# The transposes of x1 for the gate, moved from TensorE and ACT to one DMA transpose per tile

## Chip, cores and metric

The program runs on the 8 cores of one Trainium2 chip. Every core does the same work on its own batch row and on its own sixteen rows of the decoding batch (eight tokens each), and no core waits for another. The metric is the device time in microseconds (us) of the slowest core.

## What is computed

One layer of a hybrid decoder. With 1024 columns per row, in short:

```
h   = rms_norm(x);  z = h @ w_in                      # 3584 columns: su, sv, sg, q, k, v, rg
a   = silu(sg) * (gelu(su) * spatial_mix(layer_norm(gelu(sv))))
b   = silu(rg) * group_norm(retention(rotary(q), rotary(k), v))
x1  = x + rms_norm(concat(a, b) @ w_out)
y   = x1 + sigmoid(x1 @ w_gate) * (p @ w_ple)
```

The part that matters here is the last line: `x1 @ w_gate` is a product over the columns of x1, so TensorE needs x1 with its columns on the partitions, which is x1 transposed.

## The kernel before

Each core handles 17 tiles of 128 rows: 16 of the prompt, and one of the decoding batch, which stands at position 7 and also reads and writes retention states (`st`, `ss_out`). The weights are loaded once, through a ring of staging buffers, and cast to bf16. Four sets of buffers (`s_x`, `s_xt`, `s_qk`, ...; NSLOT = 4) serve the tiles in turn.

The order of TensorE's work is the order in which the program is written. Positions 0 to 3 go first, interleaved by hand with the arrival of the weights. From position 5 on a loop runs: in the step of position pos it does, on TensorE, `zq(pos)`, `gate` and `ple` of pos-2, `zk(pos)`, `mixtr(pos-1)`, `zv(pos)`, `out(pos-1)`, `zsv(pos)`, `qktr(pos)`, `zsu(pos)`, `scores(pos)`, `zsg(pos)`, `uo(pos)`, `zrg(pos)`, `x1tr(pos-1)`, `sgu(pos)`. All z steps are eight 128x512 matmuls (L627); `out` (L864) and `gate` (L900) are sixteen each.

ACT, DVE, POOL and the DMA issues on SP are ordered by a planner at build time: it lists operations by the remaining length of their chain, with costs and latencies that are written in the source, and fixes one order for each of them. At run time each engine goes through its row in that order, and an instruction whose semaphore isn't there holds up all that stand behind it on that engine. All DMAs are issued from SP and run in one queue.

The operations that the change and the prediction speak of:

- `out` ends with DVE: L874 scales the product, L876 adds it to x, and L878 writes x1 as bf16 into `s_qk`.
- `x1tr` transposes `s_qk` block by block on TensorE into the PSUM bank `ps_t` (L887), and ACT copies the bank into `s_xt` (L890). `mixtr` (L848, L850, copied by L854) and `qktr` (L743, L745, copied by L748) use the same bank.
- `gate` (L900) multiplies `s_xt` with the gate's weights; ACT's L904 takes the result, and DVE's L917 and L919 end the tile, whose rows go out as `yp` (L922).
- `sgu` (L835, L837) waits for `s_vx`, which DVE's L688 and L691 make out of the normalised v half.
- `load_xT` brings the next tile's x, already transposed, into `s_xst`; POOL's L582 casts it into the `s_xt` that `gate` has just read.
- `s_inter` casts the states `st` for the tile of the decoding batch on ACT (L941) or POOL (L943) in turn, so that TensorE can use them (L947).

Of the kernel before, what the change touches and what calls it, by code (L numbers as in the profile page):

```python
# [9 lines left out]
AF = mybir.ActivationFunctionType  # L10
# [329 lines left out]
def build_program():  # L340
# [33 lines left out]
    with st:  # L374
        def sb(name, shape, dt=F32):
            return st.enter_context(nc.sbuf_tensor("s_" + name, list(shape), dt))
# [5 lines left out]
        A = P.add  # L382

        def B(name, tag=None):
            return (P.buf(name), tag)

        def PB(name, tag=None):
            return (P.buf(name, True), tag)
# [13 lines left out]
        identb = sb("identb", [128, 128], BF16)  # L402
# [26 lines left out]
        PTv = TT[:].bitcast(BF16).rearrange("p (k n) -> p k n", k=8)  # L429
# [20 lines left out]
        mm = lambda n: n / 2400.0 + 0.0025  # L450
        c_act = lambda n: 0.16 + 0.00085 * n
# [61 lines left out]
        def T(pos):  # L513
            if pos in info:
                return info[pos]
            c = Tile()
            c.pos = pos
            c.t = tiles[pos]
            c.sample = c.t == NCH
            c.s = pos % NSLOT  # L520
            c.X = Xb[c.s]
            c.A = Ab[c.s]
            c.QK = QKb[c.s]
            c.VX = VXb[c.s]
            c.KRB = KRb[c.s]
            c.KR = KRS if c.sample else c.KRB[:]
            c.SU = SUb[c.s if pos < 4 else pos % 2]
            c.PT = PTb_[c.s]
            c.RP = RPb[c.s]
            r = pos % 2  # L530
            c.r = r
            c.QR = QRb[c.s]
            c.VB = VBb[r]
            c.VH = VHb[r]
            c.SC = SCb[r]
            s = stat[c.s]
            c.ssq, c.ms, c.rstd, c.rms = s[:, 0:1], s[:, 1:2], s[:, 2:3], s[:, 3:4]
            c.e2, c.gve, c.grs = s[:, 4:8], s[:, 8:12], s[:, 12:16]
            c.ssq2, c.ms2, c.rstd2 = s[:, 16:17], s[:, 17:18], s[:, 18:19]
            c.st6, c.mv, c.ve, c.rs = s[:, 19:25], s[:, 25:27], s[:, 27:28], s[:, 28:29]  # L540
            c.gst = [s[:, 29 + 6 * h:35 + 6 * h] for h in range(4)]
            c.gmvall = s[:, 53:61].rearrange("p (h a) -> p h a", h=4)
            c.gmv = [s[:, 53 + 2 * h:55 + 2 * h] for h in range(4)]
            c.o_done = False
            c.g_done = False
            info[pos] = c
            return c
# [333 lines left out]
        def x1tr(pos):  # L881
            c = T(pos)
            BX = [B("QT_%d" % c.s, ("x1", pos)), B("KT_%d" % c.s, ("x1", pos))]

            def f(e):
                for k in range(8):
                    m = e.transpose(out=PTv[:, k, :], in_=c.QK[:, k, :], identity=identb[:])  # L887
                return m
            A("pe", f, reads=BX + [B("identb")], writes=[PB("PT", (pos, "x1"))], cost=8 * mm(128))
            A("act", lambda e: e.activation(out=c.A[:], in_=PTv, func=AF.Copy),  # L890
              reads=[PB("PT", (pos, "x1"))], writes=[B("A_%d" % c.s, ("x1", pos))], cost=c_act(1024))

        def gate(pos, g0=0):
            c = T(pos)
# [126 lines left out]
        for cc in range(4):  # L1021
# [12 lines left out]
                         reads=[BT_, B("b40f"), B("b40h")], writes=[B("b40l")], cost=0.4)  # L1034
# [3 lines left out]
                         reads=[B("stg%d" % i1), B("cf")], writes=[B("wsT")], cost=1.2)  # L1038
# [46 lines left out]
        for k in range(2):  # L1085
# [6 lines left out]
                         reads=[B("stg%d" % i3), B("cf")], writes=[B("wsTs")], cost=1.2)  # L1092
# [5 lines left out]
        mixtr(3)  # L1098
        out(2, 0)
        x1tr(0)  # L1100
        out(3, 2)
        x1tr(1)
        gate(0, 0)
        ple(0, 2)
        load(4)
        x1tr(2)
        zq(4)
        gate(1, 0)
# [149 lines left out]
```

How the kernel before makes its waits and increments, by code:

```python
        def run(engname, e):  # L263
            for o in plan.order:
                if o.eng != engname:
                    continue
                for d in o.waits:
                    e.wait_ge(d.sem, d.val)
                inst = o.fn(e)
                if o.slot is not None:
                    inst.then_inc(o.sem, 16)
                elif o.needed:
                    inst.then_inc(o.sem, 1)
            if engname == "sp":
                for o in plan.order:
                    if o.store:
                        e.wait_ge(o.sem, o.val)
```

## Time and profile before

| | |
|---|---|
| median of 3 runs | 516.82 us (516.74 to 517.24) |
| the profiled execution, its own time | 512.86 us |
| its span on the slowest core (core 7) | 511.3 us |
| spans of the 8 cores | 505.1 to 511.3 us |
| PE busy / ACT busy / DVE busy / POOL busy | 426.2 / 237.4 / 287.1 / 262.5 us |
| mean granted TensorE clock, core 7 | 0.946 |

The span is the time from the first to the last instruction of a core; the execution's own time has 1.6 us more around it. The profiled execution is 4.0 us shorter than the median of the timed runs, so differences are worked out on the profile and then laid on the median. Busy times of the engines overlap, and a share of the whole span is an average over very different stretches: up to about 130 us the weights arrive, from 160 to 310 us the loop runs with the tile of the decoding batch in it, from 310 to 476 us it repeats with little else around it, and the rest is the end of the last tile.

### The profile page before, as it was taken

Reading aid. Unit: us, or ns where it says so; the run is one execution under the profiler, and the core shown is the slowest. Engines: PE = TensorE matmul, PEld = TensorE weight load, DVE = VectorE, ACT = ScalarE, POOL = GpSimd, SP = SyncE. Lnnn points to the kernel's source line nnn. Section 1 sums busy time; section 2 is a strip of 40 time slices with the busy share of each in tenths; the row PEclk is TensorE's granted clock in tenths of the full one; section 3 lists DMA queues with packets and bytes.
Section 4 is the critical chain, followed back from the end, with each engine's and each line's share of the span. In section 5 each row is a group of like instructions: output and inputs, shape, how many; then the busy total and the mean of one; then the engine's idle time right before and its main releaser. Section 6 shows DMA issues by size and latency. Waiting matters only on the chain.

```text
span 511.3 us, 8025 instructions; the slowest of 8 cores (505.1 to 511.3 us)
## 1 busy us (share of the span) xinstructions
PE 426.2 (83%) x2521; PEld 206.5 (40%) x2521; DVE 287.1 (56%) x584; ACT 237.4 (46%) x310; POOL 262.5 (51%) x337
## 2 busy tenths in 40 slices
PE   0657978998899799887688979999999999999545
PEld 0223434443444444444343434444444545444211
DVE  0454777668464748444357474647474757575241
ACT  0253847674453636472431532736355554545220
POOL 1435434952467464667637475465564736353300
PEclk9977989999999999999798989999999999999777
DMA  7999799955744035358326932130403020101001
GB/s 194 321 323 297 244 266 313 318 192 181 234 159 145 0 96 192 127 167 259 110 82 167 291 100 103 42 116 31 144 2 134 2 82 1 42 1 42 21 41 42
DMA packets 49757, 71.90 MB, mean 141 GB/s; under 512 B 3172, under 2 KB 32652, under 8 KB 49716
## 3 DMA queue, kind: packets, MB, share of 16 engines
q1 hardware_dynamic: 49716, 71.39, 44.4%
q8 instruction: 21, 0.34, 0.3%
q14 instruction: 20, 0.16, 0.1%
HBM read 57.75 MB, written 13.63 MB: 140 GB/s over the span
## 4 chain that ended last, share of the span: by engine, by line
PE 56%; DMA 13%; issue 9%; ACT 8%; DVE 6%; POOL 5%; SPq 1%; POOLq 0%; DVEq 0%; ACTq 0%
PE ps_z L627 25%; PE ps_g L900 12%; PE ps_g L864 9%; DMA s_stage<-w_in 8%; PE ps_g L913 2%; ACT s_qk L748 2%; DMA s_stage<-w_out 2%; DMA s_stage<-st 2%; ACT s_tmp L680 1%; PE ps_t L887 1%; ACT s_win L485 1%; DMA s_pst<-pT 1%; POOL s_tmp L732 1%; ACT L680 1%; PE ps_g L975 1%
## 5 line engine op out<-in xcount | busy, mean ns | idle before, releaser
L627 PE MATMUL ps_z<-s_win,s_xt 128*128 128x512 bf16 x952 | 237.2, 396 | 26.2 <-POOL s_xt L582 12.2
L627 PEld LDWEIGHTS ps_z<-s_win,s_xt 128*128 128x128 bf16 x952 | 91.5, 101 | 132.4 <-issue 47.0
L900 PE MATMUL ps_g<-s_wgate,s_xt 128*128 128x512 bf16 x272 | 66.0, 399 | 2.3 <-ACT s_xt L890 1.3
L864 PE MATMUL ps_g<-s_wout,s_xt 128*128 128x512 bf16 x272 | 62.2, 382 | 1.5 <-DVE s_ba L874 1.0
L874 DVE SCALAR_TENSOR_TENSOR s_ba<-ps_g,s_stat,s_gpost 128x1024 f32<-128x1024 f32 x17 | 21.8, 1284 | 61.7 <-POOL s_stat L871 61.6
L917 DVE SCALAR_TENSOR_TENSOR s_ba<-s_ba,ps_g 128x1024 f32<-128x1024 f32 x17 | 20.8, 1221 | 44.0 <-ACT s_ba L904 41.6
L904 ACT ACTIVATE s_ba<-ps_g 128x1024 f32<-128x1024 f32 x17 | 17.4, 1024 | 59.8 <-PE ps_g L900 56.9
L900 PEld LDWEIGHTS ps_g<-s_wgate,s_xt 128*128 128x128 bf16 x272 | 27.3, 102 | 37.0 <-issue 9.5
L652 POOL TENSOR_TENSOR s_kr<-s_tmp 128x512 bf16<-128x512 f32 x16 | 27.1, 1695 | 27.7 <-DVE s_tmp L644 27.7
L864 PEld LDWEIGHTS ps_g<-s_wout,s_xt 128*128 128x128 bf16 x272 | 26.5, 99 | 33.9 <-issue 3.8
L684 POOL TENSOR_SCALAR s_stat<-s_stat 128x1 f32<-128x1 f32 x17 | 7.3, 430 | 56.3 <-DVE s_stat L683 56.2
L867 ACT ACTIVATE s_xt<-ps_g 128x1024 bf16<-128x1024 f32 x17 | 17.4, 1024 | 39.6 <-PE ps_g L864 39.6
L642 DVE TENSOR_TENSOR s_tmp<-ps_z,s_rope 128x512 f32<-128x512 f32 x34 | 23.5, 690 | 21.6 <-PE ps_z L627 20.2
L854 ACT ACTIVATE s_xt<-ps_t 128x1024 bf16<-128x1024 bf16 x17 | 17.4, 1022 | 35.8 <-PE ps_t L850 35.7
L652 POOL TENSOR_TENSOR s_qr<-s_tmp 128x512 bf16<-128x512 f32 x17 | 22.5, 1324 | 13.7 <-DVE s_tmp L644 13.7
L712 POOL TENSOR_TENSOR s_su<-s_su,s_tmp 128x512 f32<-128x512 f32 x17 | 22.2, 1308 | 12.6 <-ACT s_tmp L710 7.8
L869 POOL TENSOR_SCALAR s_stat<-s_stat 128x1 f32<-128x1 f32 x17 | 4.1, 243 | 46.3 <-ACT s_xt L867 46.0
L721 POOL TENSOR_TENSOR s_kr<-s_tmp 128x512 bf16<-128x512 f32 x17 | 22.0, 1294 | 8.7 <-DVE s_tmp L785 8.3
L785 DVE TENSOR_SCALAR s_tmp<-ps_g,s_stat 128x128 f32<-128x128 f32 x68 | 23.3, 403 | 5.4 <-POOL s_stat L781 5.4
L482 DVE TENSOR_SCALAR s_win<-s_stage,s_gT 128x512 bf16<-128x512 f32 x24 | 12.6, 561 | 22.2 <-DMA s_stage<-w_in 22.0
L710 ACT ACT_TABLE_LOAD x14 | 18.0, 1283 | 15.0 <-PE ps_z L627 12.9
L669 POOL TENSOR_TENSOR s_vh<-s_vb,s_cf 128x512 bf16<-128x512 bf16 x17 | 18.1, 1062 | 10.6 <-ACT s_vb L666 10.5
(114 smaller groups left out, 714.3 us busy)
## 6 DMA issues: line engine op xcount, KB each, us to landing
s_stage<-w_in SPq DMA_DIRECT2D x22, 512.0 KB, 9.2
s_x<-x SPq DMA_DIRECT2D x17, 512.0 KB, 3.7
yp<-s_x SPq DMA_DIRECT2D x16, 512.0 KB, 2.7
s_xst<-xT SPq DMA_DIRECT2D x13, 512.0 KB
s_stage<-st SPq DMA_DIRECT2D x20, 256.0 KB, 5.0
s_stage<-w_out SPq DMA_DIRECT2D x7, 512.0 KB, 7.2
s_xst<-w_in SPq DMA_DIRECT2D x6, 512.0 KB
s_stage<-w_gate SPq DMA_DIRECT2D x6, 512.0 KB, 8.6
```

The lines of the kernel that those rows point to most:

```text
L627: m = e.matmul(out=zb, lhsT=c.A[:, k, :], rhs=win[:, k, nb * 512:(nb + 1) * 512], start=(k == 0), stop=(k == 7))
L642: A("dve", lambda e: e.tensor_tensor(out=h4(ra[:]), in0=zb3, in1=cos2, op=ALU.mult), reads=[BZ, Bs(c, "RP")], writes=[BA_], cost=0.67)
L652: A("pool", lambda e: e.tensor_tensor(out=dst, in0=ra[:], in1=rb[:], op=ALU.add), reads=[BA_, BB_], writes=[BD], cost=1.3, after=aft)
L669: A("pool", lambda e: e.tensor_tensor(out=h4(c.VH[:]), in0=h4(c.VB[:]), in1=wk.unsqueeze(2).to_broadcast([128, 4, 128]), op=ALU.mult), rea ...
L710: A("act", lambda e: e.activation(out=sg[:], in_=zb, func=AF.Silu, scale=c.rstd), reads=[BZ, Bs(c, "rstd")], writes=[BSG], cost=0.62, aset ...
L712: A("pool", lambda e: e.tensor_tensor(out=c.SU[:], in0=c.SU[:], in1=sg[:], op=ALU.mult), reads=[BSU(c), BSG], writes=[BSU(c)], cost=1.3)
L721: A("pool", lambda e: e.tensor_tensor(out=c.KRB[:], in0=ot[:], in1=g2[:], op=ALU.mult), reads=[BOT, BG2], writes=[B("KR_%d" % c.s, ("mix", ...
L785: A("dve", lambda e, h=h: e.tensor_scalar(out=ot[:, h * 128:(h + 1) * 128], in0=o4[:, h, :], scalar1=c.gmv[h][:, 0:1], scalar2=c.grs[:, h: ...
L864: m = e.matmul(out=gbank(g0 + n), lhsT=c.A[:, k, :], rhs=wout[:, k, n * 512:(n + 1) * 512], start=(k == 0), stop=(k == 7))
L874: A("dve", lambda e: e.scalar_tensor_tensor(out=bt[:], in0=pg, scalar=c.rstd2, in1=gpost[:], op0=ALU.mult, op1=ALU.mult), reads=BG + [Bs(c ...
L900: m = e.matmul(out=gbank(g0 + n), lhsT=c.A[:, k, :], rhs=wgate[:, k, n * 512:(n + 1) * 512], start=(k == 0), stop=(k == 7))
L917: A("dve", lambda e: e.scalar_tensor_tensor(out=th[:], in0=th[:], scalar=1.0, in1=pg, op0=ALU.add, op1=ALU.mult), reads=[BTH] + BG, writes ...
```

## The change

In place of TensorE's eight transposes and ACT's copy, `x1tr` now issues one DMA transpose from SP, from `s_qk` to `s_xt`, with a semaphore of its own for each of the four buffers (`tr0` to `tr3`). `gate` waits for that semaphore. The PSUM bank `ps_t` is no longer touched by `x1tr`. The lines behind it move up by 6 (L900 becomes L894, L930 becomes L924, and so on).

```diff
         def x1tr(pos):
             c = T(pos)
             BX = [B("QT_%d" % c.s, ("x1", pos)), B("KT_%d" % c.s, ("x1", pos))]
-
-            def f(e):
-                for k in range(8):
-                    m = e.transpose(out=PTv[:, k, :], in_=c.QK[:, k, :], identity=identb[:])
-                return m
-            A("pe", f, reads=BX + [B("identb")], writes=[PB("PT", (pos, "x1"))], cost=8 * mm(128))
-            A("act", lambda e: e.activation(out=c.A[:], in_=PTv, func=AF.Copy),
-              reads=[PB("PT", (pos, "x1"))], writes=[B("A_%d" % c.s, ("x1", pos))], cost=c_act(1024))
+            A("sp", lambda e: e.dma_start_transpose(out=c.A[:], in_=c.QK[:].rearrange("p k n -> p (k n)")),
+              reads=BX, writes=[B("A_%d" % c.s, ("x1", pos))], slot="tr%d" % c.s, nbytes=1 << 18)
```

What it moves in the rows of the engines, at three places. The first is TensorE near the end of a step of the loop, between `zrg` (L627) and `gate`. Before:

```order
L627 MATMUL ps_z<-s_win,s_xt 128x512 [waits c_act]
L627 MATMUL ps_z<-s_win,s_xt 128x512 x7
L887 MATMUL ps_t<-s_identb,s_qk 128x128 [waits c_dve]
L887 MATMUL ps_t<-s_identb,s_qk 128x128 x7
L835 MATMUL ps_g<-s_e40b,s_b40l 128x512 [waits c_dve]
L837 MATMUL ps_g<-s_vx,s_wsTb 128x64 x8
L627 MATMUL ps_z<-s_win,s_xt 128x512 [waits c_act]
L627 MATMUL ps_z<-s_win,s_xt 128x512 x7
L900 MATMUL ps_g<-s_wgate,s_xt 128x512 [waits c_act]
```

The same place now:

```order
L627 MATMUL ps_z<-s_win,s_xt 128x512 [waits c_act]
L627 MATMUL ps_z<-s_win,s_xt 128x512 x7
L835 MATMUL ps_g<-s_e40b,s_b40l 128x512 [waits c_dve]
L837 MATMUL ps_g<-s_vx,s_wsTb 128x64 x8
L627 MATMUL ps_z<-s_win,s_xt 128x512 [waits c_act]
L627 MATMUL ps_z<-s_win,s_xt 128x512 x7
L894 MATMUL ps_g<-s_wgate,s_xt 128x512 [waits d_tr0]
```

The L887 rows are gone, `sgu` (L835) stands directly behind `zrg`, and the gate waits for a DMA where it waited for ACT.

The second place is SP's row where the last weights (`w_ple`) are loaded and positions 0 to 3 reach their gate; `s_pst` is the staging buffer of the input p:

```order
 L607 DMA s_pst<-pT 128x256 [waits c_pool]
 L465 DMA s_stage<-w_ple 128x1024 x2
-L607 DMA s_pst<-pT 128x256 [waits c_pool] x2
+L884 DMA_TRANSPOSE s_xt<-s_qk 128x8x128 [waits c_dve]
+L607 DMA s_pst<-pT 128x256 [waits c_pool]
+L884 DMA_TRANSPOSE s_xt<-s_qk 128x8x128 [waits c_dve] x2
+L607 DMA s_pst<-pT 128x256 [waits c_pool]
 L465 DMA s_stage<-wsTs 128x1024
```

The transpose of position 0 stands right behind the two loads of `w_ple`, and the later loads stand behind transposes that wait for DVE.

The third place is SP's row in the step of position 7, where the states `st` are loaded. Before:

```order
L922 DMA yp<-s_x1 128x1024 [waits c_dve]
L592 DMA s_x1<-x 128x1024 [waits d_oy1]
L930 DMA s_stage<-st 128x4x128 [waits c_act]
L930 DMA s_su2<-st 128x4x128 [waits c_pool]
L930 DMA s_su3<-st 128x4x128 [waits c_act]
```

And now:

```order
L916 DMA yp<-s_x1 128x1024 [waits c_dve]
L592 DMA s_x1<-x 128x1024 [waits d_oy1]
L884 DMA_TRANSPOSE s_xt2<-s_qk2 128x8x128 [waits c_dve]
L924 DMA s_stage<-st 128x4x128 [waits c_act]
L924 DMA s_su2<-st 128x4x128 [waits c_pool]
L924 DMA s_su3<-st 128x4x128 [waits c_act]
```

The transpose of position 6 stands ahead of a run of state loads. In the loop's later steps each transpose stands between the load of an x and the next xT. DVE's row keeps its order there, and ACT's row only loses its L890, in the whole program.

## Rows read from the trace of the kernel before

**Rows 1.** The page, span and busy times (us, share of the span).

```profile
span 511.3 us, 8025 instructions; the slowest of 8 cores (505.1 to 511.3 us)
...
PE 426.2 (83%) x2521; PEld 206.5 (40%) x2521; DVE 287.1 (56%) x584; ACT 237.4 (46%) x310; POOL 262.5 (51%) x337
```

**Rows 2.** Windows: stretch, length, busy us per engine, PEclk, DMA share, GB/s.

```profile
310.00:476.00 166.00, 156.87 (x971) 78.77 (x969) 98.86 (x212) 85.17 (x107) 92.36 (x114) 1.00 0.17 58
476.00:512.00 36.00, 18.11 (x72) 7.70 (x72) 9.46 (x11) 5.21 (x6) 2.43 (x4) 0.74 0.08 32
```

**Rows 3.** Groups by line, 310 to 476 us: busy us, mean ns, idle before.

```profile
L890 ACT ACTIVATE s_xt<-ps_t 128x1024 bf16<-128x1024 bf16 x7 | 7.1, 1016 | 0.0
...
L887 PE MATMUL ps_t<-s_identb,s_qk 128*128 128x128 bf16 x56 | 4.3, 219 | 0.0
```

**Rows 4.** Timeline, one step of the loop: start us, us, what.

```profile
355.87 3.62 PE L900 MATMUL ps_g<-s_wgate,s_xt 128*128 128x512 bf16 x16
...
374.02 0.66 DVE L878 CAST s_qk<-s_x 128x1024 bf16<-128x1024 f32 x1
...
376.46 0.68 DVE L691 TENSOR_TENSOR s_vx<-s_tmp,s_gln 128x512 bf16<-128x512 f32 x1
376.89 0.61 PE L887 MATMUL ps_t<-s_identb,s_qk 128*128 128x128 bf16 x8
377.44 0.39 PE L835 MATMUL ps_g<-s_e40b,s_b40l 40*128 40x512 bf16 x1
...
379.73 3.62 PE L900 MATMUL ps_g<-s_wgate,s_xt 128*128 128x512 bf16 x16
```

**Rows 5.** DMA: the main queue; issues with KB each, us to landing.

```profile
q1 hardware_dynamic: 49716, 71.39, 44.4%
...
s_stage<-st SPq DMA_DIRECT2D x20, 256.0 KB, 5.0
...
ss_out<-s_stage SPq DMA_DIRECT2D x10, 256.0 KB, 3.0
...
sp_out<-s_Sst SPq DMA_DIRECT2D x1, 256.0 KB, 2.3
...
s_gT<-gT SPq DMA_DIRECT2D x1, 4.0 KB, 2.2
```

**Rows 6.** Timeline, positions 0 to 3 at the end of the weights.

```profile
110.23 0.89 SPq L465 DMA_DIRECT2D s_stage<-w_ple  x2
110.55 0.69 DVE L878 CAST s_qk<-s_x 128x1024 bf16<-128x1024 f32 x1
...
117.87 3.61 PE L900 MATMUL ps_g<-s_wgate,s_xt 128*128 128x512 bf16 x16 [0.99 <-DVE s_ba L874]
...
119.31 1.06 ACT L500 ACTIVATE s_wple<-s_stage 128x1024 bf16<-128x1024 f32 x1 [1.67 <-DMA s_stage<-w_ple]
...
121.69 1.04 POOL L582 CAST s_xt<-s_xst 128x1024 bf16<-128x1024 f32 x1 [0.45 <-PE ps_g L900]
...
124.19 1.89 PE L627 MATMUL ps_z<-s_win,s_xt 128*128 128x512 bf16 x8
```

**Rows 7.** Timeline, states of the decoding batch.

```profile
219.53 0.69 DVE L878 CAST s_qk<-s_x 128x1024 bf16<-128x1024 f32 x1
...
220.57 0.38 SPq L930 DMA_DIRECT2D s_stage<-st  x1
```

**Rows 8.** Chain that ended last, the same stretch: start us, us, what.

```profile
225.47 5.48 DMA s_stage<-st
```

**Rows 9.** Timeline, the last tile (PEld: weight loads).

```profile
495.21 0.69 DVE L878 CAST s_qk<-s_x 128x1024 bf16<-128x1024 f32 x1
...
498.32 6.09 PE L900 MATMUL ps_g<-s_wgate,s_xt 128*128 128x512 bf16 x16 [1.26 <-ACT s_xt L890]
...
502.97 0.15 PEld L900 LDWEIGHTS ps_g<-s_wgate,s_xt 128*128 128x128 bf16 x1 [0.28 <-issue]
503.39 0.53 PEld L900 LDWEIGHTS ps_g<-s_wgate,s_xt 128*128 128x128 bf16 x3 [0.27 <-issue]
```

## Prediction

> **What bounds the kernel now.** I read the page first, then the windows, then the timeline of single steps. TensorE is busy 83% of 511.3 us [rows 1]. That average hides where the rest goes, so I cut the span into stretches. From 310 to 476 us, where the loop repeats, PE is busy 156.9 of 166 us at the full granted clock, and the DMA engines are busy 17% [rows 2]. There a step is bounded by PE plus a few short waits, and transfers have room. In the last 36 us PE is busy half the time and its clock averages 0.74 [rows 2]: that is one chain of dependent operations with nothing beside it. The gate follows the gate of the step before by 379.73 - 355.87 = 23.86 us [rows 4].
>
> **What is removed.** In that stretch are 56 transposes, seven tiles of eight, and seven copies by ACT of 1.016 us each [rows 3]. The transposes' 219 ns overlap. What they take from PE is the distance from the first of them to the next work, 377.44 - 376.89 = 0.55 us a tile [rows 4]. The reader should not multiply that by the tiles. Behind them stands `sgu`, which needs `s_vx`, and DVE's L691 ends at 376.46 + 0.68 = 377.14 [rows 4]. Without the transposes PE arrives at 376.89 and waits until about 377.22, with 0.08 us for the semaphore. So a step gains 377.44 - 377.22 = 0.22 us. I take this step for seven tiles of the loop: **-1.5 us**, bounded by 0 (where `s_vx` is later still) and 7 x 0.55 = 3.9 us (where it is never late). ACT's copies I cost at nothing: ACT is busy 85 of 166 us [rows 2], and no instruction waited for ACT because of L890 in these rows (idle before it 0.0, [rows 3]). DVE's order in these steps doesn't change.
>
> **What is added.** One transfer of 256 KB, SBUF to SBUF, for each tile. The trace has no DMA transpose, so I bound its time T from issue to landing. Below: `sp_out`, 256 KB out of SBUF in pieces of 512 bytes, lands in 2.3 us [rows 5]. It is hard to see a transpose beat that. Above: x1 is 128 rows of eight 256-byte pieces, 1024 pieces, 64 for each of 16 engines. A packet of the main queue takes 0.444 x 511.3 x 16 / 49716 = 0.073 us on average [rows 1, 5], so 64 take 4.7 us, on top of the 2.2 us that even 4 KB needed [rows 5]: 6.9 us. Between them the nearest row is `ss_out`, the same size from SBUF with 512 pieces, at 3.0 us, 0.8 us over the 2.2 [rows 5]. With twice the pieces I take 2.2 + 1.6 = **3.8 us**.
>
> Where it lies in the loop: the cast to bf16 ends at 374.02 + 0.66 = 374.68 and the gate starts at 379.73 [rows 4]. The cover is 5.05 us. TensorE's gain takes 0.22 of it and the semaphore before the issue about 0.1, so a T up to 4.7 us costs nothing there. At 3.8 us it is hidden by `zrg`, `sgu` and the next `zq`. On SP the instruction waits for DVE with only the next xT behind it, in a stretch where the engines move 58 GB/s [rows 2].
>
> That is not so at three other places.
>
> *Position 0.* Its cast ends at 110.55 + 0.69 = 111.24, but its transpose is issued behind both loads of `w_ple` (SP busy with them from 110.23 to 111.12), and the second of them is what ACT's L500 waited for until 119.31 [rows 6]. The queue is the same, so the transpose lands after it. I allow 1 us for its own bytes: 120.3, and the gate, now at 117.87, is 2.4 us late [rows 6]. Next late is what the gate releases: POOL's L582 needs the gate's `s_xt`, starts 0.37 us behind its last 3.45 us and takes 1.04 us, so it ends at 120.3 + 3.45 + 0.37 + 1.04 = 125.2, and `zq` of position 4 goes from 124.19 to 125.3 [rows 6]. Of these 1.1 us the missing transposes of position 3 give back 0.45: **+0.7 us**. Bounds: 0 if the queue empties earlier, +4.3 with a T of 6.9 us.
>
> *Position 6.* The cast ends at 220.22 and the first state load behind the transpose now goes at 220.57 [rows 7]. If SP is held only for an issue of 0.4 to 0.5 us (a state load holds it 0.38 us, [rows 7]), the load goes 0.2 us later, and 256 KB of other bytes are ahead of it. If SP is held for all of T, it goes 3.5 us later. These loads end on the chain, 5.48 us in one piece [rows 8]. I take **+1.0 us**, near the lower end, since for all DMAs in the trace SP is free long before the data lands.
>
> *The last tile.* From the end of the cast (495.21 + 0.69 = 495.90) to the gate (498.32) there are 2.42 us [rows 9]. With the transfer it is 0.1 + 3.8 us: **+1.5 us**, bounded by 0 (T = 2.3) and 4.6 (T = 6.9). Then the clock: the gate's weight loads stand 0.42 us apart up to 503.39 and then three follow within 0.53 us [rows 9], the lower and the upper level (1.2 and 2.4 GHz). Before the gate the transposes had been running on PE. Without them PE has been idle for longer when the gate begins. If all sixteen then run at 0.42 to 0.43 us, the gate takes 6.8 us in place of about 5.9: +0.9; if the clock rises as long after the gate's start as now, 0. I take **+0.5 us**.
>
> **Sum.** -1.5 + 0.7 + 1.0 + 1.5 + 0.5 = **+2.2 us**, on the profiled execution 512.86 + 2.2 = 515.1 us. The timed runs have a median 4.0 us above that execution, and I carry the difference over: 516.82 + 2.2 = **519.0 us**. By the Trainium skill, Advanced Engine Details and Errata, X-Bar Transpose (TRN2), a transposing DMA is as fast as a regular one; with the 2.3 us of `sp_out` for T, position 6 at 0.2 us and no loss at the end the sum would be about -0.6 us, 516.2 us, and no run here shows the rule.
>
> **Rivals.** *The transfer is longer than its cover.* Then each gate waits for it, and the gate sets the next cast, 374.68 - 355.87 = 18.81 us behind the gate before [rows 4]. A step becomes 18.81 + 0.1 + T. It decides from T = 4.95 us. At 6.9 us a step is 25.81, 1.95 us more; over seven tiles 13.7 us, plus 4.6 and 0.9 at the end, 2 for the state loads and 4.3 at position 0: +25.5 us, 542 us. For it: the crossing of rows and columns may cut the transfer into smaller pieces than any row shows. Against it: stores of this size land in 2.3 to 3.0 us [rows 5]. The Trainium skill, VectorE: DVE Perf Modes, The three transpose paths, gives 1309 ns for a 128x128 block by DMA against 390 ns on TensorE, and its rules take TensorE where PSUM will do. If eight blocks followed one another, an estimate from that page is 10.5 us for T and, by the same sum with 3 at the states and 7 at position 0, about 575 us. No row shows whether they do.
>
> *Faster.* T is 2.3 us, the end loses nothing, the clock returns as before, SP is held 0.2 us at the states, and `s_vx` turns out not to be late once the step moves: -3.9 + 0.7 + 0.2 = -3.0 us, 513.8 us. It decides where the gain per step exceeds 0.3 us. Against it stands L691's end, 0.25 us after PE would arrive [rows 4].
>
> *Nothing to see.* The work taken from PE is paid back at the three places to within a microsecond: 516 to 518 us.
>
> **How the numbers follow.** A measurement of this kernel can tell about 0.2%, 1.0 us, from no change. The forecast's case, transfer hidden in the loop and a loss at the places around it, has 0.42; its own range is 517.9 to 523 us. The long transfer has 0.33, nothing to see 0.15, faster 0.10. That gives faster 0.10, same 0.15, slower 0.75. For 8 in 10 the range must take in most of the long transfer: from 515 us, which leaves out about 0.08, to 548 us, a little beyond the upper bound of T, which leaves out about 0.12.
>
> **What would show it.** In the profile after, the DMA transposes' time to landing is the first thing to read: below 4.7 us the gates of the loop start without a wait for it and a step lasts about 23.6 us; above 5 us each gate shows a wait for a DMA and a step lasts 18.9 us + T. `sgu` should now show a wait for L691 in most steps. At position 0 the gate should wait for its transpose until about 120 us; at the end the gap from cast to gate should be T plus 0.1, with the gate's weight loads 0.42 us apart for longer. SP's rows show how long a transpose holds SP, and the state loads behind position 6's how late they are. The prediction is wrong if T lies outside 2.3 to 6.9 us, if SP is held for microseconds at each transpose, or if the loop gains the whole 0.55 us a step.

## The result, and the profile after

The changed kernel takes 519.42 us in the median against 516.7 us for the kernel before on the same chip, 20 executions of each. The ratio is 1.0054 with a 95% interval of [1.0031, 1.0077]: 2.8 us slower, between 1.6 and 4.0. Intervals leave out executions in which one half of the chip ran at a lower clock than the other; where only two cores did, an execution can still count. The profiled execution has 518.38 us, its slowest core (core 1) a span of 516.5 us.

The page after, span, busy times and the main DMA queue (packets, MB, share):

```profile
span 516.5 us, 7751 instructions; the slowest of 8 cores (505.0 to 516.5 us)
...
PE 420.8 (81%) x2385; PEld 198.6 (38%) x2385; DVE 286.7 (56%) x584; ACT 221.3 (43%) x293; POOL 261.4 (51%) x337
...
q1 hardware_dynamic: 67668, 75.85, 48.8%
```

PE has 5.4 us less work and ACT 16.1 us less than in [rows 1], and the span is 5.2 us longer. Only busy time that stands on the path is worth anything. The queue carries 67668 - 49716 = 17952 more packets [rows 5], 1056 for each of the 17 transposes.

The transposes by line (ns min, median, max; first and last start), and the time to landing:

```profile
L884 SPq DMA_TRANSPOSE s_xt<-s_qk x17: 1216/1218/1441, 112.2 to 500.4; - x17
...
DMA to landing us min/median/max: 3.1/3.1/6.9
```

In the median a transfer lands 3.1 us behind its issue, and SP is held for 1.22 us of it. The two waits of PE that the change touches (us in all, times, longest):

```profile
PE ps_g L894 <- DMA s_xt<-s_qk: 10.6, 2, 9.1
PE ps_g L835 <- DVE s_vx L691: 5.3, 8, 1.8
```

The wait of `sgu` in the same view of the kernel before:

```profile
PE ps_g L835 <- DVE s_vx L691: 2.7, 2, 1.4
```

So on this core two of 17 gates wait for their transpose, the first and the last. On two other cores the gate of position 5 waits too, for 0.8 and 0.9 us; from position 6 to 15 no gate does on any core. `sgu` waits for `s_vx` in eight places, where it was two. One step of the loop, timeline, answering to [rows 4]:

```profile
378.78 0.66 DVE L878 CAST s_qk<-s_x 128x1024 bf16<-128x1024 f32 x1
379.51 1.22 SPq L884 DMA_TRANSPOSE s_xt<-s_qk  x1
381.22 0.68 DVE L691 TENSOR_TENSOR s_vx<-s_tmp,s_gln 128x512 bf16<-128x512 f32 x1
...
382.04 0.37 PE L835 MATMUL ps_g<-s_e40b,s_b40l 40*128 40x512 bf16 x1 [0.22 <-DVE s_vx L691]
384.31 3.62 PE L894 MATMUL ps_g<-s_wgate,s_xt 128*128 128x512 bf16 x16
...
402.46 0.66 DVE L878 CAST s_qk<-s_x 128x1024 bf16<-128x1024 f32 x1
```

The transpose has landed at about 379.51 + 3.1 = 382.6, and the gate comes at 384.31 without a wait. The casts are 402.46 - 378.78 = 23.68 us apart, where a step was 23.86. The start of the program, answering to [rows 6]:

```profile
111.08 0.89 SPq L465 DMA_DIRECT2D s_stage<-w_ple  x2
111.39 0.69 DVE L878 CAST s_qk<-s_x 128x1024 bf16<-128x1024 f32 x1
112.16 1.44 SPq L884 DMA_TRANSPOSE s_xt<-s_qk  x1
...
116.80 5.20 SPq L884 DMA_TRANSPOSE s_xt<-s_qk  x2
...
119.28 3.61 PE L894 MATMUL ps_g<-s_wgate,s_xt 128*128 128x512 bf16 x16 [1.51 <-DMA s_xt<-s_qk]
```

The first transpose stands behind both loads of `w_ple`, lands after 6.9 us, at about 119.1, and the gate waits 1.51 us for it. The row of 5.20 us holds the next two, of 1.22 us each: between them SP waits for the cast of position 2, which ends at 120.71, and what stands behind them in its row waits with it. And the last tile, answering to [rows 9]:

```profile
499.61 0.69 DVE L878 CAST s_qk<-s_x 128x1024 bf16<-128x1024 f32 x1
500.38 1.22 SPq L884 DMA_TRANSPOSE s_xt<-s_qk  x1
503.60 5.99 PE L894 MATMUL ps_g<-s_wgate,s_xt 128*128 128x512 bf16 x16 [9.07 <-DMA s_xt<-s_qk]
```

From the end of the cast to the gate there are 3.30 us, where there were 2.42. The 9.07 us of the row count from the end of TensorE's work before, so most of them is the wait for x1 itself.

### The profile page after: what moved, and what is told of

It reads as the page before. It is cut to its first block, busy times and chain, and to the rows that moved or that the text cites. A ratio compares the mean times of both kernels' runs of the same rounds, so it can differ in the third digit from the quotient of the medians.

```text
span 516.5 us, 7751 instructions; the slowest of 8 cores (505.0 to 516.5 us)
## 1 busy us (share of the span) xinstructions
PE 420.8 (81%) x2385; PEld 198.6 (38%) x2385; DVE 286.7 (56%) x584; ACT 221.3 (43%) x293; POOL 261.4 (51%) x337
## 2 busy tenths in 40 slices
DMA packets 67707, 76.32 MB, mean 148 GB/s; under 512 B 21124, under 2 KB 50604, under 8 KB 67668
## 3 DMA queue, kind: packets, MB, share of 16 engines
q1 hardware_dynamic: 67668, 75.85, 48.8%
## 4 chain that ended last, share of the span: by engine, by line
PE 48%; DMA 17%; issue 9%; DVE 8%; POOL 7%; ACT 7%; SPq 2%; POOLq 0%; DVEq 0%; ACTq 0%
PE ps_z L627 21%; PE ps_g L894 10%; PE ps_g L864 10%; DMA s_stage<-w_in 6%; DMA s_xst<-w_in 3%; PE ps_g L907 2%; DMA s_stage<-st 2%; ACT s_tmp L680 2%; DMA s_stage<-xT 2%; DMA s_pst<-pT 1%; DVE s_x L876 1%; DMA s_stage<-wsT 1%; DVE s_vx L691 1%; DMA ss_out<-s_stage 1%; ACT L680 1%
## 5 line engine op out<-in xcount | busy, mean ns | idle before, releaser
L627 PE MATMUL ps_z<-s_win,s_xt 128*128 128x512 bf16 x952 | 239.8, 399 | 29.6 <-POOL s_xt L582 13.4
L627 PEld LDWEIGHTS ps_z<-s_win,s_xt 128*128 128x128 bf16 x952 | 91.9, 101 | 137.2 <-issue 52.0
L894 PE MATMUL ps_g<-s_wgate,s_xt 128*128 128x512 bf16 x272 | 67.5, 405 | 10.6 <-DMA s_xt<-s_qk 10.6
L894 PEld LDWEIGHTS ps_g<-s_wgate,s_xt 128*128 128x128 bf16 x272 | 27.8, 104 | 47.1 <-issue 20.4
L684 POOL TENSOR_SCALAR s_stat<-s_stat 128x1 f32<-128x1 f32 x17 | 7.1, 420 | 56.3 <-DVE s_stat L683 56.2
L869 POOL TENSOR_SCALAR s_stat<-s_stat 128x1 f32<-128x1 f32 x17 | 5.4, 319 | 48.7 <-ACT s_xt L867 48.7
L712 POOL TENSOR_TENSOR s_su<-s_su,s_tmp 128x512 f32<-128x512 f32 x17 | 22.3, 1309 | 12.5 <-ACT s_tmp L710 12.5
L785 DVE TENSOR_SCALAR s_tmp<-ps_g,s_stat 128x128 f32<-128x128 f32 x68 | 23.3, 404 | 4.7 <-POOL s_stat L781 4.5
```

The source lines that it names most:

```text
L627: m = e.matmul(out=zb, lhsT=c.A[:, k, :], rhs=win[:, k, nb * 512:(nb + 1) * 512], start=(k == 0), stop=(k == 7))
L712: A("pool", lambda e: e.tensor_tensor(out=c.SU[:], in0=c.SU[:], in1=sg[:], op=ALU.mult), reads=[BSU(c), BSG], writes=[BSU(c)], cost=1.3)
L785: A("dve", lambda e, h=h: e.tensor_scalar(out=ot[:, h * 128:(h + 1) * 128], in0=o4[:, h, :], scalar1=c.gmv[h][:, 0:1], scalar2=c.grs[:, h: ...
L894: m = e.matmul(out=gbank(g0 + n), lhsT=c.A[:, k, :], rhs=wgate[:, k, n * 512:(n + 1) * 512], start=(k == 0), stop=(k == 7))
```

## The experiments

Twelve kernels (e0 to e11) ran in three batches, each batch on one chip beside the kernel before; the first, e0, is the changed kernel again. Ten of the others differ from it in `x1tr`, one of them (e6) in the place of `sgu` as well; e7 is the kernel before with `sgu` moved. One condition chooses the tiles that go over TensorE and ACT as before; all others go by DMA:

```diff
         def x1tr(pos):
             ...
+            if pos < 9 or pos == NCH:
+                def f(e):
+                    for k in range(8):
+                        m = e.transpose(out=PTv[:, k, :], in_=c.QK[:, k, :], identity=identb[:])
+                    return m
+                A("pe", f, reads=BX + [B("identb")], writes=[PB("PT", (pos, "x1"))], cost=8 * mm(128))
+                A("act", lambda e: e.activation(out=c.A[:], in_=PTv, func=AF.Copy),
+                  reads=[PB("PT", (pos, "x1"))], writes=[B("A_%d" % c.s, ("x1", pos))], cost=c_act(1024))
+                return
             A("sp", lambda e: e.dma_start_transpose(out=c.A[:], in_=c.QK[:].rearrange("p k n -> p (k n)")),
```

A stage is followed by the distance between the starts of two gates, as a mean over the eight cores of the profiled execution, worked out from their timelines (us; for e2 over cores 4 to 7, since cores 0 to 3 of its execution show a mean granted clock of 0.90):

| DMA transposes at positions | gate 3 to 4 | 8 to 14, six steps | ratio to before |
|---|---|---|---|
| none (before) | 29.99 | 143.56 | |
| all (after) | 30.62 | 142.53 | 1.0054 |
| all, again (e0) | 30.08 | 142.38 | 1.0066 |
| 4 to 16 (e2) | 30.68 | 142.53 | 1.0124 |
| 0 to 15 (e3) | 30.47 | 142.41 | 1.0109 |
| 4 to 15 (e1) | 31.02 | 142.71 | 1.0022 |
| 0 to 3 (e8) | 29.94 | 143.54 | 1.0037 |
| 4 to 8 (e9) | 31.07 | 143.45 | 1.0016 |
| 4 to 8, and TensorE's transposes too (e11) | 30.00 | 143.33 | 1.0009 |
| 9 to 15 (e4) | 30.00 | 142.70 | 0.9982 |
| 9 to 15, `sgu` later (e6) | 30.06 | 140.97 | 0.9951 |
| none, `sgu` later (e7) | 30.00 | 143.14 | 1.0002 |
| 9 to 15, twice each (e5) | 30.00 | 148.81 | 1.0124 |
| 16 alone, the last tile (e10) | 29.99 | 143.38 | 1.0040 |

**The first batch: the changed kernel again, and the ends taken out.**

> The changed kernel once more, on the chip of the three that follow. Both theories: 2 to 3.5 us above the kernel before (ratio 1.004 to 1.007). The profile again shows steps of the loop of 23.6 to 23.7 us, transposes that land in 3.1 us away from other traffic, and SP held for about 1.2 us by each.

Measured: 1.0066 [1.004, 1.0092], 3.4 us. The loss is real, and the steps of the loop are short again, 23.69 us.

```diff
+            if pos < 4 or pos == NCH:
```

> DMA transposes for positions 4 to 15 only; positions 0 to 3 and 16 transpose on TensorE and ACT as before. My theory: the loss is at the weights' end and in the last tile, and the loop gains 0.17 to 0.22 us a step, so this kernel is 1.0 to 1.5 us below the one before (ratio 0.997 to 0.998). The first rival: the loss is in the step of the decoding batch, where SP is held 1.2 us ahead of the state loads; then this kernel stays 1 to 2.5 us above the one before. The second rival: transfers of the transposes slow the others throughout; then too it stays above.

Measured: 1.0022 [0.9996, 1.0047]. The gain that I expected from the loop isn't there, though the loop's steps are short, 23.69 us. The distances between the gates show a loss where I hadn't looked: from gate 3 to gate 4 there are 31.02 us in place of 29.99.

```diff
+            if pos < 4:
```

> TensorE transposes for positions 0 to 3 only, DMA for all others, the last tile too. My theory: 0.7 to 1.0 us above the loop-only kernel, because the last gate waits 3.2 us for its transpose in place of 2.4, so 0 to 0.7 us below the kernel before (ratio 0.9985 to 1.000). If the end were free, it equals the loop-only kernel. The gate of position 0 comes as early behind its cast as before.

```diff
+            if pos == NCH:
```

> TensorE transposes for the last tile only, DMA for positions 0 to 15. My theory: the start's loss stays (2 to 3 us) and the end's goes, so 1.5 to 2.5 us above the kernel before (ratio 1.003 to 1.005). The rival that the start costs nothing: at or below the kernel before.

Measured: 1.0124 [1.0068, 1.0179] and 1.0109 [1.0034, 1.0183], both slower than the whole change, which the sum of parts below doesn't explain. Only 6 and 4 executions counted, with intervals of more than half a per cent to either side. In three of the six and one of the four, cores 0 and 1 show a mean granted clock of 0.89 to 0.91, where the other cores show 0.94 to 0.96, and one of these two sets the time, 522.6 to 524.9 us. The other six take 518.2 to 519.7 us, as the changed kernel itself does on that chip (518.6 in the median). So neither is shown to be slower than the whole change, nor faster; they led me to try each end by itself.

**The second batch: the loop alone.**

> DMA transposes at positions 9 to 15 alone; the others go over TensorE and ACT as before. Theory (the loop gains its 0.17 to 0.22 us a step, and what ate this gain in the kernel with DMA at positions 4 to 15 is the lower granted clock at positions 4 to 8): positions 4 to 8 take their old time, a step from position 9 on lasts 23.69 us in place of 23.86, so seven steps give 1.2 to 1.5 us, a ratio of 0.997 to 0.998. Rival (a DMA transpose costs a step something that the gates' distances don't show, on SP or in the queue): 1.000 to 1.002, as the kernel with twelve of them gave.

Measured: 0.9982 [0.9941, 1.0023], with gate 3 to 4 back at 30.00 us, and 143.56 - 142.70 = 0.86 us less in the six steps. That is close to what the theory wanted. The interval doesn't exclude no change, and the steps are the better evidence. Now each DMA transpose is issued twice:

```diff
+            if 8 < pos < NCH:
+                A("sp", lambda e: e.dma_start_transpose(out=c.A[:], in_=c.QK[:].rearrange("p k n -> p (k n)")),
+                  reads=BX, writes=[B("A_%d" % c.s, ("x1", pos))], slot="ts%d" % c.s, nbytes=1 << 18)
```

> As the kernel with DMA transposes at positions 9 to 15, but each of these issued twice in a row, to the same place. Theory (the cover of 5.05 us hides a transfer of 3.1 us, and a step becomes 18.9 us plus the time to landing where this exceeds 4.8): if the second starts when the first has landed, both take 6.2 us, each gate waits for a DMA for 1.4 us and a step lasts 25.1 us, +9.9 us over seven steps against the kernel with single ones, a ratio of 1.016 to 1.018 to the kernel before. If the two run side by side, the second lands 1.2 us behind the first, at 4.3 us, no gate waits, and the step stays at 23.7 us. Rival (transposes in the loop cost by their traffic, whatever the cover): the steps lengthen without a wait of the gate for a DMA.

Measured: 1.0124 [1.0087, 1.016]. One step, timeline of the slowest core:

```profile
402.84 0.68 DVE L878 CAST s_qk<-s_x 128x1024 bf16<-128x1024 f32 x1
...
403.59 1.23 SPq L893 DMA_TRANSPOSE s_xt<-s_qk  x1
...
406.80 1.22 SPq L896 DMA_TRANSPOSE s_xt<-s_qk  x1
...
407.31 0.37 PE L835 MATMUL ps_g<-s_e40b,s_b40l 40*128 40x512 bf16 x1 [0.63 <-DVE s_vx L691]
...
410.17 3.61 PE L906 MATMUL ps_g<-s_wgate,s_xt 128*128 128x512 bf16 x16 [0.41 <-DMA s_xt<-s_qk]
```

The second is issued when the first has landed, both write the same buffer. From the cast's end (403.52) to the gate there are 6.65 us, and now the gate does wait for a DMA. The six steps last 24.4 to 25.5 us, not 25.1 throughout: the planner put the cast earlier in DVE's order, so that from the gate before (385.50 on this core) to the cast's end there are 18.02 us in place of 18.81. 18.02 + 6.65 = 24.67 is the step. That is less than the 25.1 expected, and so is the ratio. But a transfer that outlasts its cover does set the step, and the threshold of the prediction is of the right kind. Next, `sgu` of positions 9 to 15 goes behind the next step's `zq`, with DMA transposes (e6) and without (e7); `u` is `pos - 1`, `SPOS` is 7 and `NCH` is 16:

```diff
             zq(pos)
+            if u > SPOS + 1:
+                sgu(u)
             ...
             x1tr(u)
-            sgu(pos)
+            if pos <= SPOS + 1 or pos == NCH:
+                sgu(pos)
```

> As the kernel with DMA transposes at positions 9 to 15, with the sgu of positions 9 to 15 moved behind the next step's zq, so that s_vx is long there when TensorE comes to it. Theory (what capped the gain of a step at 0.17 to 0.22 us is sgu's wait for s_vx): the whole 0.55 us of the transposes comes off, a step lasts 23.3 us, seven steps give 3.5 to 3.9 us, a ratio of 0.992 to 0.9935. Rival (something else is late next, such as the gate's transpose, whose cover shrinks by 0.4 us, or the chain over ACT and DVE from zrg to the next out): the step stays at 23.6 to 23.7 us, 0.997 to 0.998.

> The kernel before with the sgu of positions 9 to 15 moved behind the next step's zq, and no DMA transposes. Theory (before, the transposes on TensorE filled the time until s_vx was there, so there was hardly a wait to take away): the step stays within 0.1 us of 23.86 us, a ratio of 0.999 to 1.001. Rival (the move of sgu by itself is worth a few tenths of a microsecond a step, whatever becomes of the transposes): the step falls by 0.2 us or more, 0.997 or below.

Measured: 0.9951 [0.9921, 0.998] with DMA transposes, 1.0002 [0.9969, 1.0035] without. So neither of the two edits gives much by itself, and together they give 0.5%: this is the lowest ratio of the study, and the only one whose interval lies below 1. A step lasts 140.97 / 6 = 23.50 us, not the 23.3 that I expected. Timeline of core 0 in the kernel with both:

```profile
413.28 3.62 PE L627 MATMUL ps_z<-s_win,s_xt 128*128 128x512 bf16 x16
...
414.98 1.26 POOL L712 TENSOR_TENSOR s_su<-s_su,s_tmp 128x512 f32<-128x512 f32 x1 [0.33 <-ACT s_tmp L710]
415.12 1.68 DVE L691 TENSOR_TENSOR s_vx<-s_tmp,s_gln 128x512 bf16<-128x512 f32 x1
...
416.20 1.72 POOL L732 TENSOR_TENSOR s_tmp<-s_tmp,s_ggn 128x512 f32<-128x512 f32 x1
...
416.94 0.37 PE L835 MATMUL ps_g<-s_e40b,s_b40l 40*128 40x512 bf16 x1
```

L691 now takes 1.68 us in place of 0.68 and ends at 416.80; `sgu` follows 0.14 us later. So `s_vx` still ends last, only 0.2 us behind the sixteen matmuls in front, which would have let `sgu` in at about 413.28 + 3.45 = 416.73. In DVE's order it now stands behind four L774 and one L776, where in these steps before it stood behind one L774 and was done when POOL's L712 began; now L712 and L732 run beside it. In all fourteen traces no L691 lasts over 1 us without an operation of POOL on 512 columns beside it, though some of 0.68 us have one too. That POOL is what stretches it was not tried.

**The third batch: each place alone.**

```diff
+            if pos >= 4:
```

> DMA transposes at positions 0 to 3 alone, the rest as before: the start by itself. The prediction's term for it is +0.7 us (gate of position 0 about 2.4 us late, most of it absorbed before zq of position 4), a ratio of 1.0014. Rival (the start carries most of what the whole change loses, since in the profile after the later stages show a loss of less than 1 us): +2 to +3 us, 1.004 to 1.006. In either case the gate of position 0 waits for its DMA transpose for 1 us or more, and the steps of the loop last 23.86 us.

Measured: 1.0037 [1.0014, 1.006], +1.9 us. Gate 0 waits for its transpose, 0.77 to 3.92 us, and on four of the eight cores it then runs at the lower granted clock for part of its time. The slowest core, timeline:

```profile
112.69 1.96 SPq L893 DMA_TRANSPOSE s_xt<-s_qk  x1
...
117.07 6.00 SPq L893 DMA_TRANSPOSE s_xt<-s_qk  x2
...
121.75 6.48 PE L903 MATMUL ps_g<-s_wgate,s_xt 128*128 128x512 bf16 x16 [3.92 <-DMA s_xt<-s_qk]
...
128.42 1.04 POOL L582 CAST s_xt<-s_xst 128x1024 bf16<-128x1024 f32 x1 [5.98 <-PE ps_g L903]
...
129.61 1.89 PE L627 MATMUL ps_z<-s_win,s_xt 128*128 128x512 bf16 x8 [0.52 <-POOL s_xt L582]
```

The gate takes 6.48 us where it takes 3.61 at full clock, and POOL's L582 and `zq(4)` follow it: `zq(4)` starts 7.86 us behind the gate's start, 6.32 in [rows 6]. The four transposes need 4.7 to 8.8 us to land on this core, beside the weights, and 3.0 to 8.8 us over all eight.

```diff
+            if pos < 4 or pos > 8:
```

> DMA transposes at positions 4 to 8 alone. The prediction's term for this stretch is +1.0 us, put down to SP, held longer ahead of the state loads, and to their bytes, 1.002. Rival (the granted clock): at position 4 TensorE now waits 1.77 us for s_vx in one piece where the transposes used to break that wait, and the clock falls to its lower level behind it on most cores, as in the kernels with a DMA transpose there: the distance from the gate of position 3 to that of position 4 is 30.6 to 31.0 us in the mean of the cores in place of 29.99, and the whole is +1 to +2 us, 1.002 to 1.004, with the distances from position 6 to 8 as before.

Measured: 1.0016 [0.9987, 1.0045], +0.8 us, with 31.07 us from gate 3 to 4. Core 0 at the `sgu` between these gates (in the step of position 5), timeline, and the window of 6 us from its start:

```profile
177.66 0.37 PE L835 MATMUL ps_g<-s_e40b,s_b40l 40*128 40x512 bf16 x1 [1.76 <-DVE s_vx L691]
177.96 0.49 PE L837 MATMUL ps_g<-s_vx,s_wsTb 128*128 128x64 bf16 x8
178.26 3.51 PE L627 MATMUL ps_z<-s_win,s_xt 128*128 128x512 bf16 x8
```

```profile
177.66:183.66 6.00, 5.95 (x26) 2.54 (x28) 3.30 (x13) 0.63 (x1) 2.15 (x3) 0.72 0.00 0
```

`zq` behind `sgu` takes 3.51 us, not 1.89: the granted clock averages 0.72 there, so part of it is at 1.2 GHz. This is so on six of the eight cores, where the gates are 31.10 to 31.68 us apart; on the other two the clock stays at 1.00 and the distance is 30.00.

The same kernel loses at a second place. Core 2, the slowest, at the gate of position 5:

```profile
202.46 0.66 DVE L878 CAST s_qk<-s_x 128x1024 bf16<-128x1024 f32 x1
...
205.99 1.24 SPq L893 DMA_TRANSPOSE s_xt<-s_qk  x1
...
210.40 5.30 PE L903 MATMUL ps_g<-s_wgate,s_xt 128*128 128x512 bf16 x16 [2.46 <-DMA s_xt<-s_qk]
```

SP issues the transpose 205.99 - 203.12 = 2.87 us behind the end of the cast, because the load of an x stands in front of it, and beside the first loads of `st` it lands after 4.3 us. The gate waits 2.46 us and then takes 5.30, where others take 3.6. On cores 0 and 7 this gate waits 1.55 and 1.86 us, on the other five it doesn't wait for the DMA. The last two kernels of the batch:

```diff
+            if pos < 4 or pos > 8:
             ...
+            def g(e):
+                for k in range(8):
+                    m = e.transpose(out=PTv[:, k, :], in_=c.QK[:, k, :], identity=identb[:])
+                return m
+            A("pe", g, reads=BX + [B("identb")], writes=[PB("PT", (pos, "x1"))], cost=8 * mm(128))
```

> As the kernel with DMA transposes at positions 4 to 8 alone, but there TensorE does its eight transposes too, into PSUM, and nobody reads what they write (ACT doesn't copy it): the data go by DMA, and TensorE's wait at position 4 is broken as before. Theory (the clock fell because that wait was left whole): the distance from the gate of position 3 to that of position 4 returns to 30.0 us with the clock at its full level behind sgu on all cores, and the whole comes back by 0.6 to 1.0 us against the kernel without them. Rival (the DMA transposes themselves, their traffic or what they hold up, slow that step): it stays at 30.6 to 31.0 us.

Measured: 1.0009 [0.9973, 1.0046], and a median of 517.65 us against 520.01 us without the idle transposes, on the same chip. By the medians that is 2.4 us, more than expected; by the ratios, 1.0009 against 1.0016, it is 0.4 us with intervals that overlap, so its size in the whole isn't settled. From gate 5 to gate 6 there is another microsecond, 27.90 us against 28.88. There too the granted clock averages 0.72 in the 6 us from the `sgu` in between, on four cores without the idle transposes and on none with them. But the gate of position 5 also waits less in this execution, 0.61 and 0.75 us on two cores, so not all of that microsecond need be the clock's. Core 0 at the same place, in the same two views:

```profile
173.37 0.61 PE L895 MATMUL ps_t<-s_identb,s_qk 128*128 128x128 bf16 x8
173.40 1.76 DVE L691 TENSOR_TENSOR s_vx<-s_tmp,s_gln 128x512 bf16<-128x512 f32 x1
175.30 0.37 PE L835 MATMUL ps_g<-s_e40b,s_b40l 40*128 40x512 bf16 x1 [1.32 <-DVE s_vx L691]
175.61 0.41 PE L837 MATMUL ps_g<-s_vx,s_wsTb 128*128 128x64 bf16 x8
175.85 1.89 PE L627 MATMUL ps_z<-s_win,s_xt 128*128 128x512 bf16 x7
```

```profile
175.30:181.30 6.00, 5.95 (x34) 2.79 (x36) 4.17 (x14) 0.64 (x2) 3.43 (x5) 1.00 0.00 0
```

Work that nobody reads makes this step faster, by 31.07 - 30.00 = 1.07 us in the mean. With it the clock stays at 1.00 on all eight cores and the gates are 30.00 us apart on each. `sgu` starts 27.72 us behind the gate of position 3 in both kernels, since `s_vx` decides; the transposes stood in time that was lost anyway, and with them TensorE stayed at 2.4 GHz through it. The DMA transposes are in both kernels, so it isn't they that slow this step. The other profiles say the same: where the eight transposes are left out of this step (after, e0, e1, e3, e9), the clock falls behind `sgu` on 4, 1, 6, 3 and 6 of eight cores, and where they stand (the other eight kernels, without e2) on none of 64. So it doesn't fall each time, and in the repeat of the whole change this step loses only 0.09 us.

```diff
+            if pos < NCH:
```

> DMA transpose for the last tile alone. The prediction's terms for it are +1.5 us (time to landing 3.8 us) and +0.5 us (the clock rises later under the gate), together +2.0 us, 1.004. Theory after the result (the transfer lands in 3.1 us and the clock rises no later): from the cast's end to the gate 3.3 us in place of 2.42, +0.9 us and nothing for the clock, 1.001 to 1.002.

Measured: 1.004 [1.0013, 1.0066], +2.1 us (0.7 to 3.4). By the profile the gate follows the cast's end by 3.37 to 3.42 us on the eight cores, where it was 2.42 or 2.43: +0.97 us. From the cast's end to the end of the program there are 16.14 us in the mean, against 14.81 to 15.03 in the three other kernels of the batch: 1.1 to 1.3 us. The gate lasts 5.50 to 6.27 us. With TensorE's transposes it lasts 4.94 to 6.12 in the kernel before and 4.94 to 6.56 with DMA at the first four positions, so the clock's share isn't told apart.

## Why the prediction came out

It put 519.0 us and the mechanism "hidden in the loop, a loss at the places around it"; 519.42 us was measured. The mechanism is right. That the figure came within 0.4 us is in part luck: the loop gave less and position 0 cost more than said, one term is right for another reason, and the places measured by themselves add up to more than the whole. By terms (us, a ratio's difference from 1 times 516.8 us):

| term | predicted | measured alone |
|---|---|---|
| loop, positions 9 to 15 | -1.5 | -0.9 (-3.0 to 1.2), six steps: -0.86 |
| position 0 | +0.7 | +1.9 (0.7 to 3.1), with positions 1 to 3 |
| position 6 and the state loads | +1.0 | +0.8 (-0.7 to 2.3), with 4, 5, 7, 8 |
| the last tile | +2.0 | +2.1 (0.7 to 3.4), of it +0.97 seen in the gap |
| sum | +2.2 | +3.9; all at once +2.8 (1.6 to 4.0) |

**The time to landing** was taken as 3.8 us and is 3.1, below the 4.95 us from which the rival of the long transfer decides; in the profile after no gate waits from position 6 to 15. Position 5 is a place that the prediction didn't list: its transpose lands in 3.1 to 5.4 us over the cores of the profiles after, e0 and e9, and its gate waits for it on two, five and three of them. The kernel with doubled transposes shows that this rival's mechanism exists. The Trainium skill, Advanced Engine Details and Errata, X-Bar Transpose (TRN2), has transposing DMAs as fast as regular ones. The trace agrees: 3.1 us beside 2.3 for `sp_out` and 3.5 for `ss_out`, all of 256 KB, in the profile after. The estimate of 10.5 us, eight blocks of 1309 ns in a row by the Trainium skill, VectorE: DVE Perf Modes, The three transpose paths, did not show.

**The loop** gains because TensorE's row is shorter, and the gain is capped by `s_vx`, as said. A step gains 0.17 us where 0.22 was said, because from the end of L691 to `sgu` there are 382.04 - 381.90 = 0.14 us and not the 0.08 taken: 377.44 - 377.14 - 0.14 = 0.16. The other point that was off is "I take this step for seven tiles": four of the seven distances from gate 8 to gate 15 are shorter, three by 0.17 us and one by 0.38. From gate 9 to 10 and from 14 to 15 `sgu` came right behind `s_vx` before the change already: on core 0 at 350.65 us behind an L691 that ends at 350.50, and at 471.39 us after a wait of 1.40. The kernels with `sgu` moved show the cap: there the same DMA transposes are worth 143.14 - 140.97 = 2.2 us in six steps and not 0.9. For ACT's copies the prediction read the wrong column: "idle before it 0.0" is ACT's own idle time. Its claim holds all the same; in the trace before, on core 7, the last gate alone waits for L890, 1.26 us [rows 9].

**Position 0** is the term with the wrong size. The gate's delay was right in kind (its transpose lands behind `w_ple`) and in size: it starts at 121.22 us in the mean of the cores, 1.9 to 2.5 us later than in the three other kernels of that batch, where 2.4 was said. The step that failed is that most of it is absorbed before `zq(4)`, "+0.7 us". Nothing absorbs it: from gate 0 to gate 4 there are 61.33 us, against 60.60 and 60.90 in the kernels with DMA at the last tile alone and with the idle transposes. One reason is the clock: the gate lasts 5.09 to 6.48 us on four cores in place of 3.61. SP was held 1.2 to 3.5 us for a transpose there, not 0.4 to 0.5. The timed interval, 0.7 to 3.1 us, just reaches what was said.

**Position 6** came out in size, with the wrong cause. SP is held about three times as long as I took (1.22 us), and the first state load goes 2.09 us behind the cast's start in the profile after, where it was 1.04 [rows 7]. Still the distance from gate 5 to gate 7 is 27.90 + 41.47 = 69.37 us in the kernel with the idle transposes, 27.83 + 41.62 = 69.45 before: the state loads had room for it. What costs in this stretch is the clock behind `sgu`'s wait at position 4, and the wait of the gate of position 5. The prediction had looked at the clock only at the end of the program. The trace before held the warning: `sgu` there already waits for `s_vx`, and the transposes were the work in front of that wait (core 0, timeline):

```profile
177.84 0.37 PE L835 MATMUL ps_g<-s_e40b,s_b40l 40*128 40x512 bf16 x1 [1.32 <-DVE s_vx L691]
```

**The last tile** has the loss foreseen, 0.97 us of the +1.5 for the transfer, and 1.1 to 1.3 us up to the end of the program. Whether the clock rises later under the gate stays open, and so does what the timed 2.1 us (0.7 to 3.4) holds beyond that.

The rival *faster* fell: SP, the start and the end each cost more than it allowed, and `s_vx` is late. *Nothing to see* fell with the two measurements of the whole change, both of whose intervals lie above 1.003. Why the first batch's kernels with one end on TensorE gained nothing over the whole change stays open.

## What to carry to other kernels

Work taken off the busiest engine is worth what the next wait on that engine leaves of it; look for the operand that arrives next, and move its reader as well, or the gain stays small, here at 0.9 of 2.2 us. A DMA in place of compute was free here only where the data had time to spare: move it in the steps of the steady loop, and keep the engine's own way where a transfer stands in one chain or behind other loads, here at the start, at the end and among the first state loads. Before work is taken out from in front of a wait, read how the clock stands behind that wait: it may be the work that kept it up.

## What the runs showed of the hardware

- A DMA transpose of 128x1024 bf16 from SBUF to SBUF landed in 3.0 to 3.2 us in the loop of the profile after, where the queue is otherwise quiet, in 3.1 to 5.4 us at position 5 beside the first state loads, and in 3.0 to 8.8 us beside the weights (e8). It moved 1056 packets and held SP for 1.22 us in the loop and 1.2 to 3.5 us at the start (e8); a plain load held SP for 0.38 us [rows 7].
- Where TensorE had stood idle for 1.76 to 1.77 us in one piece before `sgu`, the granted clock fell from 2.4 to 1.2 GHz behind it on six of eight cores in e9, for a loss of 1.1 to 1.7 us each, and on 20 of 40 over five kernels. Where about 0.5 us of transposes stood in front and 1.32 us of idle time remained, it fell on none of 64 over eight kernels, the one with the idle transposes and the kernel before among them. The Trainium skill, TensorE: Matmul & The Clock Gate, Part 4: PE-mode transpose, says that transposes in TensorE's transpose mode don't count as busy time in the same way; in these kernels the clock stayed up with them, and the measurement decides. Whether they run in the mode that the page means, no row shows.
